# Issuing the modulation pieces of the expert loops from ScalarE's DMA queue instead of SyncE's

## The diff under test

The four loads of a unit's pieces, with the bias row, are issued in the program of ScalarE at the beginning of steps 0 to 3, ahead of its split of the next u tile, and no longer in the program of SyncE. The waits before each load, its source, its buffer and the semaphores it raises are the same.

```diff
                 def loads(h, u, loads, unit, m, col):
-                    if m is not None and u < 4:
-                        work.load(sync, unit, m, col, u)
                     sync.wait_ge(v_split, h * 2 + (2 * EARLY + 2 - 2 * RING))
                     pre_v.load(sync, h + EARLY, u % RING, pre_v.sources)
                     if not (isinstance(h, int) and h >= TILES - RING):
...
                 def step(h, u, loads, unit, m, col):
+                    if m is not None and u < 4:
+                        work.load(act, unit, m, col, u)
                     if not is_last(h):
                         up_hi(h + 1, u + 1, loads + u % RING)
                     act.wait_ge(u_used, h * 2 + 4)
```

## The computation

```python
c_act = jax.nn.silu(c)
for l in range(DEPTH):
    mod = c_act @ ada_w[l] + ada_b[l]          # ada_w[l]: 1024 x 6144
    sh_mix, sc_mix, g_mix, sh_ffn, sc_ffn, g_ffn = jnp.split(mod, 6, axis=-1)
...
def blk(args):                                  # 16384 experts, 8 heads x 16 chosen per token
    ut, it, gt = args
    ue = u_tab[it]
    h = jax.nn.gelu(jnp.einsum('td,thkd->thk', ut, ue).astype(jnp.float32), approximate=False)
    w = (gt * h).astype(ut.dtype)
    return jnp.einsum('thk,thkd->td', w, v_tab[it])
```

## The kernel as it stood

| | before |
|---|---|
| time, median of 3 | 4029.53 us (4023.79 to 4033.3) |
| the profiled execution's own time | 4024.37 us |
| span of the profile | 4022.0 us |
| TensorE (PE) busy | 3454.2 us, 86% |
| VectorE (DVE) busy | 2619.5 us, 65% |
| ScalarE (ACT) busy | 1780.2 us, 44% |
| queue q1: share of 16 DMA engines | 46.6% |
| queue q10: share of 16 DMA engines | 0.0%, 70 packets |
| mean granted TensorE clock | 0.934 |

### Profiler output for the unedited kernel

One profiled execution on the slowest core, in us unless ns is written; L12 is line 12 of the kernel. 1 busy time (PEld: TensorE's weight loads), 2 busy tenths in 40 slices (PEclk: granted clock), 3 DMA queues, 4 the chain that ended last, 5 costly groups with the idle time before them and its releaser, 6 DMA issues. The chain is left out here.

```text
span 4022.0 us, 63426 instructions
## 1 busy us (share of the span) xinstructions
PE 3454.2 (86%) x19686; PEld 2987.8 (74%) x19686; DVE 2619.5 (65%) x5104; ACT 1780.2 (44%) x3229; POOL 80.7 (2%) x66
## 2 busy tenths in 40 slices
PE   4877879789999987779798799999967689798798
PEld 3766767678888877567686688888856679687697
DVE  6754559867777767554579767777756356545565
ACT  2343413845555543343316655555533235344354
POOL 0010000000000000010000000000001200000000
PEclk8988889999999998889899999999989889899899
DMA  6614433057777756305331267777742044353243
GB/s 231 201 29 143 166 105 105 13 198 240 239 242 243 237 202 205 98 32 171 138 116 63 84 220 246 242 238 241 243 160 94 6 158 188 120 188 121 85 161 121
DMA packets 271479, 636.84 MB, mean 158 GB/s; under 512 B 38911, under 2 KB 90647, under 8 KB 265198
## 3 DMA queue, kind: packets, MB, share of 16 engines
q1 hardware_dynamic: 271272, 635.04, 46.6%
q10 hardware_dynamic: 70, 0.07, 0.0%
HBM read 633.89 MB, written 1.15 MB: 158 GB/s over the span
## 5 line engine op out<-in xcount | busy, mean ns | idle before, releaser
L140 DVE TENSOR_TENSOR experts_v_lo<-v_w,experts_v_hi 128x512 fp32r<-128x512 f32 x512 | 354.5, 692 | 265.6 <-ACT experts_v_hi L137 265.3
L146 PE MATMUL experts_ps_h<-uP_lo,experts_u_hi 128*128 128x256 f32 x1728 | 488.9, 283 | 0.0
L147 PE MATMUL experts_ps_h<-uP_hi,experts_u_lo 128*128 128x256 f32 x1728 | 488.9, 283 | 0.0
L145 PE MATMUL experts_ps_h<-uP_hi,experts_u_hi 128*128 128x256 f32 x1728 | 487.9, 282 | 0.0
L137 ACT ACTIVATE experts_v_hi<-v_w 128x512 fp32r<-128x512 f32 x512 | 323.5, 632 | 334.0 <-PE expert_y L147 305.3
L145 PE MATMUL expert_y<-experts_v_hi,experts_w_hi 128*128 128x512 f32 x1024 | 414.0, 404 | 34.1 <-DVE experts_w_lo L140 33.9
L137 ACT ACTIVATE experts_u_hi<-kept 128x512 fp32r<-128x512 f32 x432 | 272.8, 632 | 323.3 <-PE experts_ps_h L147 322.8
L146 PE MATMUL expert_y<-experts_v_lo,experts_w_hi 128*128 128x512 f32 x1024 | 404.5, 395 | 0.0
L147 PE MATMUL expert_y<-experts_v_hi,experts_w_lo 128*128 128x512 f32 x1024 | 402.4, 393 | 0.0
L140 DVE TENSOR_TENSOR experts_u_lo<-kept,experts_u_hi 128x512 fp32r<-128x512 f32 x432 | 297.1, 689 | 126.9 <-ACT experts_u_hi L137 106.7
L145 PEld LDWEIGHTS experts_ps_h<-uP_hi,experts_u_hi 128*128 128x128 f32 x1728 | 330.9, 191 | 8.5
(11 more groups left out here) (521 smaller groups left out, 7637.0 us busy)
## 6 DMA issues: line engine op xcount, KB each, us to landing
v_w<-in_peer_v SPq DMA_DIRECT2D x256, 512.0 KB, 4.4
kept<-in_peer_u SPq DMA_DIRECT2D x216, 512.0 KB, 4.4
kept<-in_ada_w_all SPq DMA_DIRECT2D x140, 512.0 KB, 4.4
up_w<-in_ffn_w_up SPq DMA_DIRECT2D x44, 1024.0 KB, 5.7
od_in_w<-in_od_w_in SPq DMA_DIRECT2D x36, 1024.0 KB, 5.1
in_w<-in_w_in SPq DMA_DIRECT2D x48, 752.0 KB, 5.8
merge_w_w<-in_w_gate SPq DMA_DIRECT2D x32, 1024.0 KB, 5.1
down_w<-in_ffn_w_down SPq DMA_DIRECT2D x44, 512.0 KB, 3.5
```

The lines of the kernel that those rows point to most:

```text
L140: return dve.tensor_tensor(self.lo[at], value, self.hi[at].bitcast(F32), ALU.subtract)
L145: pe.matmul(out, left.hi[left_at], right.hi[right_at], start=start, stop=False, skip_group_check=skip)
L146: pe.matmul(out, left.hi[left_at], right.lo[right_at], start=False, stop=False, skip_group_check=skip)
L147: return pe.matmul(out, left.lo[left_at], right.hi[right_at], start=False, stop=stop, skip_group_check=skip)
```

## Timing with the edit

The kernel needs nearly the same time, 0.24% less.

The kernel after the change takes 4014.56 us in the median of 15 runs (4007.29 to 4022.53). The kernel before takes 4023.79 us in the median of 15 runs. The ratio is 0.9976, with a 95% interval from 0.9965 to 0.9987: the change makes the kernel faster by 0.24%, about 9 us. In a second comparison on another occasion the same kernel took 4015.42 us against 4022.65, a ratio of 0.9983 (0.9973 to 0.9992).

The account below looks back on a forecast made before the run. The prediction took TensorE to be the bound where the change acts and summed 4029.5 + 0 + 2 = 4031 us, 4022 to 4042 in 8 of 10 cases; if all 62.5 us of issues reached the path, 4092 us.

Parts of the forecast that it names:

- No load is waited for there, so nothing is gained: Second layer's loops: TensorE busy 590.00 of 590.00 us, so taking 140 piece loads out of SyncE's program gains 0.
- ScalarE waits for the memset, about 1 us in each layer, 2 us in all: Start of each layer's loops: ScalarE now waits for VectorE's memset, about 1 us each, entered as +2 us.
- 62.5 us of issue time hide in ScalarE's idle time: ScalarE's program ahead of the u split: 140 x 0.384 and 35 x 0.250 us of issues hide while it sits idle.
- a few tenths of a microsecond: Beginning of a round: the first issue, 0.63 us with the bias, delays ScalarE's split by this at most.
- about 2 us of slack: First half's low part: done at about 1206.6, used by TensorE at 1208.55; about 1.9 us takes up the delay.
- Pieces come later, VectorE may wait up to a microsecond in some rounds, and slack takes it up: Rounds of the loops: first piece issued an estimated 4.9 us before VectorE wants it, landing 4.4 us median, 9.0 at most.

## Afterwards

### Why the prediction missed the gain

**What sets the measured outcome.** The change makes the kernel faster by taking a blocked instruction out from ahead of an urgent one, at one place per expert layer. At the entry of the loops SyncE's program had the first modulation piece ahead of the v tile of step 0. The piece's load waits for VectorE's memset, so the v load was issued at 868.46 us where its buffer was free at 862.97. TensorE waited for the tile, 1.5 us in the first layer and 3.5 us in the second, where a stretch at half the granted clock came behind the wait. With the pieces on ScalarE, 160 matmuls around each entry take 25.70 us instead of 27.24 and 30.84, 6.7 us less together. Putting the v and u loads first in SyncE's first step, with all pieces still on SyncE, gave the same time as the change (4016.21 against 4015.42 us, before 4022.65). Holding SyncE back at the entry until the first piece had landed, with the pieces on ScalarE, made the v load 9.2 us late and the kernel 13.0 us slower (4028.38 us).

**"No load is waited for there, so nothing is gained": wrong, and the step that failed.** The claim was drawn from a window of the second layer's loops that begins at 2340 us, where TensorE is busy for 590.00 of 590.00 us. For that window it is true, and stays true: 3300 matmuls inside the loops of each layer take 527.45 us with and without the change. But the stage begins some 10 us before the window. This is the same kernel before the change, just ahead of that window and in its first microseconds (window, length, busy PE, PEld, DVE, ACT, POOL, granted clock, DMA share, GB/s):

```profile
2336.00:2340.00 4.00, 0.70 (x5) 0.50 (x5) 1.41 (x3) 2.07 (x5) 0.00 (x0) 1.00 1.01 367
2341.00:2344.00 3.00, 3.00 (x9) 2.32 (x8) 2.98 (x6) 1.05 (x2) 0.00 (x0) 0.50 0.40 122
```

TensorE is busy for 0.70 of 4.00 us in the first line. The second line lies inside the window of the prediction: TensorE counts as busy there, but at half its clock, which a busy share does not show. ScalarE's waits between 2318 and 2350 us name the cause in one row:

```profile
ACT experts_v_hi L137 <- DMA v_w<-in_peer_v: 8.0, 2, 6.1
```

A term of -6.7 us was missing from the sum. The prediction noticed the memset, but only as a wait that ScalarE would take on. It did not ask what the same wait had been holding up in SyncE's program.

**"ScalarE waits for the memset, about 1 us in each layer, 2 us in all": nothing was paid.** ScalarE issues the bias load after the memset, its split of the next u tile comes later, and TensorE has no wait there: the entries take 25.70 us each with and without that wait in ScalarE's program.

**"62.5 us of issue time hide in ScalarE's idle time": right in the outcome, and the delay was larger than said.** The issues last 0.380 and 0.253 us each on ScalarE, as they did on SyncE, and none of it reaches TensorE. But the prediction took the delay of the split at the beginning of a round for a few tenths of a microsecond, and it was 1.0 us: the split begins 2.4 us ahead of TensorE's use of it (1212.93 against 1215.33), where in the kernel before it began 3.4 us ahead (1217.57 against 1220.95). Of about 2 us of slack, which the prediction had right, 1.0 us is left.

**"Pieces come later, VectorE may wait up to a microsecond in some rounds, and slack takes it up": right.** The pieces take 5.4 us to land instead of 4.4, and VectorE waited for them 26 times, 7.8 us in all, at most 0.6 us at a time; before it never did. TensorE lost nothing by it.

**The level.** The forecast of 4031 us started from 4029.5 us, the median of three runs of the kernel before. Fifteen runs have it at 4023.79, so some 6 of the 16 us between forecast and result are in that starting point, and 9 are the missing term and the 2 us that were not paid. About 2 us are left over.

**Issue time, or the place in the program.** The Trainium skill's page "DMA: Bandwidth & Descriptors", section "Issuing engines are not separate DMA queues", says that DMAs started by several engines share the same 16 DMA engines, and that starting them from several engines at once only saves the sequencer's time to initiate them. On the sharing the traces agree: the pieces land later beside SyncE's loads. On what is saved, the measurement differs. The issue time on SyncE was worth nothing in the loops, 527.45 us either way, and what counted was 5.5 us for which a semaphore wait ahead of another load kept that load from being issued.

**What stays open.** The first comparison has 9.2 us between the medians, the second 7.2 and the entries account for 6.7. The intervals allow for that, and the rest is not explained further. In the early tiles just ahead of the two entries, which the change does not touch, the one trace of the kernel before is 2.8 to 3.0 us and 0.7 to 1.1 us slower than the four traces of the other kernels. Whether the kernel before loses this in every execution, and why, is not shown; the 6.7 us do not contain it. Low-clock stretches fall in different stages from one trace to the next. Within or right behind the stall they were seen in three of the four entries where TensorE waited for a late v tile: in the second layer of the kernel before, and in both layers of the kernel with the hold. They were seen in none of the six entries without the stall, in three traces. In the second layer the clock accounts for the part of the 5.14 us that the 3.5 us wait leaves: 3.4 us at half the clock cost an estimated 1.7 us. In the early tiles of the kernel before, low clock also came right behind waits of 2.8 and 1.8 us (at 828.5 and 2292.8 us), and at the same places of the other four traces, after waits of 1.4 to 1.7 us, it did not. That the stall brings the low clock on is likely from this, but no run set out to separate the two.

### What to carry to other kernels

When a DMA issue moves from one engine's program to another, look at what stood behind it in the old program: an issue with an unfulfilled wait blocks all later loads of that engine, and that can be worth more than the issue time. Look for it at the entry of a loop, where a buffer is set up for the first time, and choose the windows of the profile so that they include the first steps: a window that begins 10 us into a stage shows TensorE full and hides the stall. Read the granted clock beside the busy share, in short windows: TensorE at half its clock counts as busy too. The cure need not be another engine: the urgent loads ahead of the blocked one, in the first step alone, gave the same time.

### What the runs showed of the hardware

The 512 KB pieces took 5.4 us to land from ScalarE's queue beside SyncE's loads, where they took 4.4 us when all stood in SyncE's queue; u and v loads stayed at 4.4 and 4.3 us. A steady stretch of 3300 matmuls repeats to the hundredth of a microsecond (527.45 us, ten times in five traces) at full granted clock, whoever issues the loads. In these five traces the spread comes from elsewhere.

After a 3.5 us wait of TensorE the granted clock fell to 0.50, the lower level of 1.2 GHz, for 3.4 us (2340.6 to 2344.0 us of the kernel before), just after TensorE had started again (2339.8 us); with the v load held back it fell at 866.3 us, within a wait of 4.0 us, for 6.8 us. The 1.5 us wait at the first layer's entry of the kernel before was not followed by one.
